# A decoder layer's TensorE given filler matmuls, half the bias transfer, finer last transfers, a shorter root, and x on ScalarE's queue

### What does this kernel compute?

```python
h = rms_norm(x, g_mix_pre)                                  # x: 512 tokens x 2048
c_q, c_kv, k_r, sq, sk, sv = split(h @ w_in)                # 512, 512, 64, 1024, 128, 128 wide
q = up(rms_norm(c_q, g_cq), w_uq)                           # 8 heads, 128 + 64 (rotary)
k_a, v_a = up(rms_norm(c_kv, g_ckv), w_ukv), rope(k_r)      # dense causal attention: out_a
s = sq @ sk * scale + rel_bias[t5_causal_bucket(dist)]      # window of 128, 16 heads
p = exp(s - m); probs = p / (sum(p) + exp(sink - m))        # out_b = probs @ sv
mix = concat(out_a, out_b) @ w_o
x = x + rms_norm(mix, g_mix_post)
h = rms_norm(x, g_ffn_pre)
ff = (silu(h @ w_gate) * (h @ w_up)) @ w_down               # 5632 wide
x = x + rms_norm(ff, g_ffn_post)
```

### What does the change do?

Seven things are changed. ScalarE's queue loads all of x, and SyncE's queue the small constants and then only weights in the first phase. Ahead of the first step TensorE does 11 matmuls of a matrix of ones, and 6 after the output norm's sum; their results are not used. The first step is reordered so that its first eight matmuls need only ScalarE's half of the weights. The bias transfers fill 32 partitions of each head group, 32 elements longer, and ScalarE copies them, shifted, to the other 32 in steps 14 and 15. Sums over the width take 4 matmuls of 256 columns into 4 partial sums, which VectorE adds. All four quarters of the residual are made by VectorE. The last two panels come in pieces (two halves, four quarters), each with a semaphore of its own, and the last root takes one dependent VectorE step less behind ScalarE's root.

```diff
 MLA_SCALE = 1.0 / math.sqrt(NOPE + ROPE)
 SWA_SCALE = 1.0 / math.sqrt(S_DIM)
 BAND = 256
-RUN = (S_HEADS // 2 - 1) * BAND + KEYS
+SHIFT = 32
+RUN = (S_HEADS // 2 - 1) * BAND + KEYS + SHIFT
 MAGIC = 12582912.0
 TWO_PI = 2.0 * math.pi
...
 OPENED = {FIRST - 1: HIGH_SLOTS, N_UQ + 2: [S_KT], N_WO: [S_SP], N_WO + 1: [S_ONCE, S_QA], N_WO + 2: [S_SPT],
           N_WO + 7: [S_ROWS, S_TURNED]}
 X_SEMS = 4
+PIECES = (((0, 2), (2, 2)), ((0, 1), (1, 1), (2, 1), (3, 1)))
 PITCH = P + 8
+BETWEEN = 6
+EARLY = 11
 G_PRE, G_POST, G_FPRE, G_FPOST = 0, KD, 2 * KD, 3 * KD
...
         ang, kk, kh = (sb(n, A + 73 + 2 * i, [P, S]) for i, n in enumerate(("ang", "kk", "kh")))
         mask = sb("mask", A + 70, [P, S])
         sp_flat = sb("sp", A + 72, [P, S_PAIRS * BAND])
-        sp_ = sp_flat[:, :].rearrange("p (s n) -> p s n", s=S_PAIRS)[:, :, 0:KEYS]
+        sp_wide = sp_flat[:, :].rearrange("p (s n) -> p s n", s=S_PAIRS)
+        sp_ = sp_wide[:, :, 0:KEYS]
         c_rows = sb("c_rows", A, [P, KT, LORA])
...
                 elif PLACE[n] in (S_ROWS, S_TURNED):
                     sync.wait_ge(E["oa_mm"], KL)
-                if n == N_ALL - 1:
-                    for half in range(2):
-                        columns = slice(1024 * half, 1024 * half + 1024)
+                if n >= N_ALL - 2:
+                    for c, width in PIECES[n - N_ALL + 2]:
+                        columns = slice(512 * c, 512 * (c + width))
                         sync.dma_start(raw[PLACE[n]][:, columns], w_stream[stream_no(n), 0:P, columns]
-                                       ).then_inc((w_in[PLACE[n]], tail_in)[half], 16)
+                                       ).then_inc(tail_in[n, c] if c else w_in[PLACE[n]], 16)
                 elif n == 0:
                     sync.dma_start(raw[PLACE[n]][:, 0:W1_COLS], w_first[0, :, 0:W1_COLS]).then_inc(w_in[PLACE[n]], 16)
                 elif n == 1:
...
             for k in range(KD):
                 if k == 0:
-                    sync.dma_start(x_raw[:, 0, :], x_t[0, :, 0, :]).then_inc(x_in[0], 16)
-                    load(first_no(0))
-                elif k == 1:
-                    sync.dma_start(x_raw[:, 1, :], x_t[0, :, 1, :]).then_inc(x_second, 16)
-                    load(first_no(1))
-                elif k % 2 == 0:
+                    sync.dma_start(small[:, :], small_in).then_inc(small_ready, 16)
+                if k % 2 == 0 and k >= 2 * X_SEMS:
                     p = k // 2
-                    if p >= X_SEMS:
-                        sync.wait_ge(x_in[p % X_SEMS], 16 * (p // X_SEMS))
-                    sync.dma_start(x_raw[:, k:k + 2, :], x_t[p]).then_inc(x_in[p % X_SEMS], 16)
+                    sync.wait_ge(x_in[p % X_SEMS], 16 * (p // X_SEMS))
+                if k % 2 == 0 or k == 1:
                     load(first_no(k))
                 if k == 1:
                     sync.dma_start(rel_rows[0:NUM_BUCKETS, :], rel_bias).then_inc(rel_ready, 16)
...
                 nc.scalar.activation(ahead, one, func)
-            act.dma_start(small[:, :], small_in).then_inc(small_ready, 16)
+            def x_load(p):
+
+                if p >= X_SEMS:
+                    act.wait_ge(x_in[p % X_SEMS], 16 * (p // X_SEMS))
+                act.dma_start(x_raw[:, 2 * p:2 * p + 2, :], x_t[p]).then_inc(x_in[p % X_SEMS], 16)
+
+            act.dma_start(x_raw[:, 0, :], x_t[0, :, 0, :]).then_inc(x_in[0], 16)
+            act.dma_start(x_raw[:, 1, :], x_t[0, :, 1, :]).then_inc(x_second, 16)
             act.dma_start(pos_i[:, :], positions).then_inc(pos_ready, 16)
+            for p in range(1, X_SEMS):
+                x_load(p)
             act.wait_ge(E["ones_made"], 1)
             ahead_of(ACT.Square)
             act.wait_ge(small_ready, 16)
             for k in range(KD):
                 x_landed(act, k)
+                if k % 2 == 0 and k // 2 + X_SEMS < KD // 2:
+                    x_load(k // 2 + X_SEMS)
                 copy(x_hi[:, k, :], x_raw[:, k, :], small[:, G_PRE + k:G_PRE + k + 1])
                 copy(x_own[:, k, :], x_raw[:, k, WINDOW:KEYS]).then_inc(E["x_kept"], 1)
                 if k >= 3:
...
                     act.wait_ge(E["cos_made"], 1)
                     act.wait_ge(band_moved, 16)
                     for h in range(2):
-                        act.dma_start(sp_flat[T * h:T * h + T, 0:RUN],
+                        act.dma_start(sp_flat[T * h:T * h + SHIFT, 0:RUN],
                                       bass.AP(tensor=band_row.tensor, offset=h * S_PAIRS * BAND,
-                                              ap=[[1, T], [1, RUN]])).then_inc(bias_in, 16)
+                                              ap=[[1, SHIFT], [1, RUN]])).then_inc(bias_in, 16)
+                if k >= 14:
+
+                    h = k - 14
+                    act.wait_ge(bias_in, 32)
+                    copy(sp_[T * h + SHIFT:T * h + T, :, :], sp_wide[T * h:T * h + SHIFT, :, SHIFT:SHIFT + KEYS]
+                         ).then_inc(E["bias_shifted"], 1)
             act.wait_ge(used, FIRST)
             copy(cq_rows[:, :], bank[7][:, :]).then_inc(E["cq_taken"], 1)
...
                            ).then_inc(E["out_gained"], 1)
             dve.wait_ge(E["out_squared"], 4)
             gained(mg[:, 12:16, :], folded(1), G_POST, 12, 4).then_inc(E["out_gained"], 1)
+
+            def token_mean():
+
+                link(nc.vector.tensor_reduce(n_m[:, :], bank[3][:, 0:4 * T].rearrange("p (k t) -> p t k", k=4),
+                                             axis=AX.X, op=ALU.add))
+                ts(n_m[:, :], n_m[:, :], 1.0 / D, EPS, ALU.mult, ALU.add).then_inc(E["out_mean"], 1)
+
             dve.wait_ge(E["out_sum"], 1)
-            ts(n_m[:, :], bank[3][:, 0:T], 1.0 / D, EPS, ALU.mult, ALU.add).then_inc(E["out_mean"], 1)
+            token_mean()
             dve.wait_ge(E["out_root"], 1)
-            inverse_root(n_m[:, :], n_root[:, :], n_y[:, :], n_a[:, :], r_post[:, :]).then_inc(E["norm_made"], 1)
-            dve.wait_ge(E["norm_made"], 1)
+            link(inverse_root(n_m[:, :], n_root[:, :], n_y[:, :], n_a[:, :], r_post[:, :]))
             dve.wait_ge(E["out_gained"], 4)
             def quarter(c):
...
                 link(tt(x1[:, quarter(c), :], mg[:, quarter(c), :], x_own[:, quarter(c), :], ALU.add))
                 gained(x1_g[:, quarter(c), :], x1[:, quarter(c), :], G_FPRE, 4 * c, 4).then_inc(E["x1_gained"], 1)
-            x1_quarter(0)
-            x1_quarter(1)
+            for c in range(4):
+                x1_quarter(c)
             def scale_folded(fg):
                 dve.wait_ge(E["gu_folded"], fg + 1)
...
                         tt(yg[:, c, :], y_group(c), gain_rows[:, c, :], ALU.mult).then_inc(E["y_gained"], 1)
             dve.wait_ge(E["y_summed"], 1)
             ts(y_m, bank[5][:, 0:1], 1.0 / D, EPS, ALU.mult, ALU.add).then_inc(E["y_mean"], 1)
+            dve.wait_ge(E["y_mean"], 1)
+            link(ts(y_half, y_m, -0.5, None, ALU.mult))
             dve.wait_ge(E["y_root"], 1)
-            link(inverse_root(y_m, y_root, y_y, y_a, y_r))
+            link(nc.vector.reciprocal(y_y, y_root))
+            link(stt(y_a, y_y, y_y, y_half, ALU.mult, ALU.mult))
+            link(stt(y_r, y_a, 1.5, y_y, ALU.add, ALU.mult))
             dve.wait_ge(E["y_gained"], 4)
             dve.wait_ge(E["x1_rowed"], 2)
             for b in range(2):
...
                     last = mm(dst[:, T * b:T * b + T], rows[:, P * b:P * b + P], fold_m, True, True)
                 return last
+
+            pe.wait_ge(E["ones_made"], 3)
+            for _ in range(EARLY):
+
+                mm(bank[7][:, 0:2 * P], ones, ones.unsqueeze(1).broadcast_to([P, 2, P]), True, True)
             for k in range(KD):
                 n = first_no(k)
...
                 ckv = (hi[:, 2 * ROPE:2 * ROPE + LORA], lo[:, first_cols(k, ROPE, ROPE + LORA)])
                 skv = (hi[:, 2 * ROPE + LORA:ROPE + W1_COLS], lo[:, first_cols(k, ROPE + LORA, W1_COLS)])
                 pe.wait_ge(E["x_low"], k + 1)
-                pe.wait_ge(w_lo, k + 1)
-                for t in range(KT):
-                    x = [xp[:, k, P * t:P * t + P] for xp in (x_hi, x_lo)]
-                    three(bank[t][:, :], x, ckv, first, last)
-                    if t == 0:
-                        three(bank[5][:, 0:256], x, skv, first, last)
+                if k == 0:
+
+                    outs = [(bank[5][:, 0:256], 0, skv)] + [(bank[t][:, :], t, ckv) for t in range(KT)]
+                    pe.wait_ge(w_hi, 1)
+                    for dst, t, w in outs:
+                        mm(dst, x_hi[:, 0, P * t:P * t + P], w[0], True, False)
+                        mm(dst, x_lo[:, 0, P * t:P * t + P], w[0], False, False)
+                    pe.wait_ge(w_lo, 1)
+                    for dst, t, w in outs:
+                        mm(dst, x_hi[:, 0, P * t:P * t + P], w[1], False, False)
+                else:
+                    pe.wait_ge(w_lo, k + 1)
+                    for t in range(KT):
```

(48 more changed lines are left out.)

### What does the profiler show before the change?

One profiled execution on the slowest core, in us unless ns is written; L12 is line 12 of the kernel. 1 busy time (PEld: TensorE's weight loads), 2 busy tenths in 40 slices (PEclk: granted clock), 3 DMA queues, 4 the chain that ended last, 5 costly groups with the idle time before them and its releaser, 6 DMA issues.

```text
span 574.9 us, 6168 instructions; the slowest of 8 cores (570.7 to 574.9 us)
## 1 busy us (share of the span) xinstructions
PE 474.4 (83%) x2616; PEld 241.0 (42%) x2616; DVE 110.2 (19%) x215; ACT 104.3 (18%) x227; POOL 66.1 (11%) x85
## 2 busy tenths in 40 slices
PE   3999999999999979999999966767767668666564
PEld 3777764454345354444334321212214435333332
DVE  3599815334410041000000000000000000000001
ACT  6455613162212211011111000000000010000000
POOL 2467821011000021000000000000000000000000
PEclk9999999999999998999999999999999999999998
DMA  8999999999999999899999999999999999999992
GB/s 257 332 334 337 296 343 330 343 341 347 339 340 321 341 340 346 269 325 345 339 347 339 341 325 339 336 343 345 341 339 341 331 345 341 344 333 344 331 329 100
DMA packets 27677, 188.27 MB, mean 327 GB/s; under 512 B 3278, under 2 KB 3455, under 8 KB 6402
## 3 DMA queue, kind: packets, MB, share of 16 engines
q1 hardware_dynamic: 27164, 186.53, 96.2%
q10 hardware_dynamic: 486, 1.35, 0.9%
HBM read 187.33 MB, written 0.54 MB: 327 GB/s over the span
## 4 chain that ended last, share of the span: by engine, by line
PE 49%; DMA 42%; DVE 6%; ACT 2%; issue 1%; POOL 0%; SPq 0%; DVEq 0%
PE bank L412 47%; DMA raw<-w_stream 41%; DVE ang L871 1%; DMA raw<-w_first 1%; DVE low L879 1%; DVE x_lo L871 1%; ACT c_rows L595 0%; PE bank L1331 0%; DVE own_x L910 0%; PE bank L1378 0%; PE bank L1248 0%; ACT sp L702 0%; DVE stats L871 0%; DVE kk L871 0%; POOL sp L562 0%
## 5 line engine op out<-in xcount | busy, mean ns | idle before, releaser
L412 PE MATMUL bank<-raw,x_g 128*64 128x512 f32 x704 | 162.8, 606 | 36.5 <-DMA raw<-w_stream 32.4
L412 PE MATMUL bank<-raw,hid 128*64 128x256 f32 x704 | 85.5, 385 | 44.8 <-DMA raw<-w_stream 44.7
L412 PEld LDWEIGHTS bank<-raw,x_g 128*64 128x64 f32 x704 | 48.2, 138 | 141.5 <-issue 94.4
L412 PEld LDWEIGHTS bank<-raw,hid 128*64 128x64 f32 x704 | 48.9, 136 | 80.3 <-DMA raw<-w_stream 45.5
L1126 DVE TENSOR_TENSOR gu<-bank,r_ffn 128x512 f32<-128x512 f32 x11 | 7.6, 692 | 203.4 <-PE bank L412 203.4
L412 PE MATMUL bank<-high,x_hi 128*128 128x512 f32 (+1 forms) x80 | 31.3, 392 | 9.4 <-DVE low L879 9.4
L569 POOL TENSOR_TENSOR hid<-gu,act_h 128x256 f32<-128x256 f32 x11 | 8.0, 726 | 216.8 <-ACT act_h L817 216.8
L412 PE MATMUL bank<-low,x_hi 128*128 128x512 f32 (+1 forms) x80 | 30.8, 385 | 0.0
L412 PE MATMUL bank<-high,x_lo 128*128 128x512 f32 (+1 forms) x80 | 30.6, 382 | 0.0
L412 PE MATMUL bank<-raw,mix 128*64 128x512 f32 x128 | 29.5, 599 | 0.5 <-ACT mix L594 0.5
L594 ACT ACTIVATE g_rows<-bank 128x512 f32<-128x512 f32 x11 | 6.6, 597 | 104.7 <-PE bank L412 104.7
(11 more groups left out here) (225 smaller groups left out, 444.4 us busy)
## 6 DMA issues: line engine op xcount, KB each, us to landing
raw<-w_stream SPq DMA_DIRECT2D x166, 1024.0 KB, 31.4
raw<-w_first SPq DMA_DIRECT2D x7, 832.0 KB, 22.6
x_raw<-x_t SPq DMA_DIRECT2D x7, 512.0 KB, 20.7
raw<-w_stream SPq DMA_DIRECT2D x2, 512.0 KB, 30.8
sp<-band_row ACTq DMA_DIRECT2D x2, 496.0 KB, 12.4
raw<-w_first SPq DMA_DIRECT2D x2, 416.0 KB, 6.1
x_raw<-x_t SPq DMA_DIRECT2D x2, 256.0 KB, 4.5
y_t<-yg SPq DMA_DIRECT2D x1, 256.0 KB, 2.3
```

Source lines behind the costliest of these rows:

```text
L412: return nc.tensor.matmul(out_, lhs, rhs, start=first, stop=last)
```

### How fast was the old version?

| | |
|---|---|
| median of 3 runs | 574.79 us |
| the profiled execution's own time | 576.73 us |
| its span on the slowest core (core 1) | 574.9 us |
| spans of the 8 cores | 570.7 to 574.9 us |
| busy: PE, DVE, ACT, POOL | 474.4, 110.2, 104.3, 66.1 us |
| DMA | 188.27 MB, mean 327 GB/s |
| SyncE's queue (q1) | 186.53 MB |
| the chain that ended last | PE 49%, DMA 42%, DVE 6%, ACT 2% |
| bias transfers | 2 of 496 KB, 12.4 us each to landing |

### Did it help?

The changed kernel takes 569.62 us (median of 6 runs) against 574.82 us, 5.2 us less. The profiled execution of the kernel before was a long one for its kernel (576.73 us against a median of 574.8), the one after a usual one (569.59 us).

A forecast was written before the change was run, and what follows sets the result against it. The prediction took the kernel as bound for most of its span by its DMA engines, at about 341 GB/s (552 us for 188.27 MB). Gains of 3.0 + 1.8 + 0.4 + 0.7 = 5.9 us gave 568.9 us, range 566.0 to 572.0.

The forecast's parts named there:

- the dry stretch: After the output norm, DMA engines run dry for two 10 us stretches, losing about 3.6 us; 3.0 us taken as gain.
- the bias: Bias transfer cut from 992 KB to 504 KB: 1.5 us of transfer plus half of 1.6 us lost; 1.8 us taken.
- TensorE some 5 us earlier in that stage: Around the output norm: TensorE kept at work, wide sums and VectorE freed of GpSimd remove some 5 us of lateness.
- 3 us by warm matmuls at the start: At the kernel's start: warm matmuls perhaps take another 3 us off TensorE's lateness.
- x on its own queue: First 10 us, at 235 GB/s with 3.1 us lost: loading x on a separate queue may give 0.4 us.
- The end: Last panel in quarters saves about 0.5 us, the root one VectorE step of 0.16 us; 0.7 us in the sum.
- The other side: From the start on: late weights and a bias wait delay TensorE, growing the stretch after the norm; about 577 us; slower 0.04.

### Why was the prediction right?

The prediction was 568.9 us with a range of 566.0 to 572.0; 569.62 us lie inside it. Its direction and its sum (5.9 us less forecast, about 5.1 measured) were right, and several of its terms were not. That the sum came so near is in part luck: the terms for the dry stretch and for x's queue were too large, and the one for the bias was too small.

**The main cause: TensorE is early enough behind the output norm that the DMA engines no longer lose time there, and with that the bytes saved earlier count.** The kernel moves 188 MB at about 340 GB/s, and its time changes when the DMA engines do less or wait less. Before, they lost 2.7 us on the mean core at 225 to 255 us, because TensorE was late and SyncE's queue had to wait for it to free buffers (two waits of 12.1 and 8.7 us on the slowest core, 8.9 and 6.9 in the changed kernel). The stage around the norm was changed in three ways: wide sums, all quarters of the residual on VectorE, and six filler matmuls. With that stage changed alone, the loss was gone and the kernel took 1.9 us less (ratio to the kernel before 0.9967). With the halved bias transfer alone it took the same time as before (0.9997, an interval of 0.4 us more to 0.7 us less): the transfers only reached the full buffers sooner, and the loss there grew from 2.7 to 4.0 us. With all the other changes in place the same halving is worth 2.9 us (0.9961 without it, 0.9911 with it). And with the norm's stage alone put back, the changed kernel loses 3.4 us (0.9970) and the stretch costs 3.5 us again. Of the 5.1 us, that gives 1.9 us to the dry stretch, about 1 us to the end, and leaves some 2.2 us, within the intervals of the 2.9 us measured, for the bias and the rest; the bias counts only once the dry stretch is closed. The stage and the bias together, without the rest, were not run.

- *The dry stretch, taken at 3.0 of 3.6 us.* The mechanism was right. The term was too large: it was read from the slowest core, whose stretch moved 261 and 297 GB/s; the mean core lost 2.7 us there, and the stage alone gave 1.9 us. The reading was also too simple: the row with 297 GB/s (240 to 250 us) has a DMA share of 1.01, so the engines were not dry in those 10 us but moved less while busy.
- *TensorE some 5 us earlier in that stage, and 3 us by warm matmuls at the start.* The first came true. On the mean core the first gate product started 2.9 us earlier, 1.3 of that brought from the first phase; the four gate products went from 9.45 to 7.09 us and the sum of squares from 3.79 to 1.99. Without the 1.3 this is 5.8 us. The gate products go with the granted clock: on all 40 cores traced with the new stage, idle for 1.2 us before, they took 7.09 us, and on the 24 with the old one, idle for 4.2 us, 8.43 to 9.82. The three parts of the stage were not run apart. The second came true only in part: the first phase ended at 86.1 us instead of 87.4 on the mean core. With x back on SyncE's queue it ended at 84.4, 3.0 us earlier than before, so what was missing is what x's own queue took. It cost nothing, as the dry stretch closed all the same.
- *The bias, taken at 1.8 us because some of it might turn into waiting.* It was too small for the changed kernel (2.9 us) and too large for the bias by itself (0.2 us, not clear of nothing). The prediction added the terms as if each stood alone; that was its weakest step. What turns into waiting is decided by whether the buffers are full later.
- *x on its own queue, 0.4 us in the first 10 us.* This step failed: the gain that it names is not in the traces. The mean core moved 211 GB/s there before and 210 after. The Trainium skill, in "DMA: Bandwidth & Descriptors", section "Issuing engines are not separate DMA queues", says that transfers started by several engines run on the same 16 DMA engines and that issuing from more of them saves only issue time; the two rates agree. The times alone leave 0.4 us open, as with x back on SyncE's queue the kernel's ratio of 0.9922 can't be told from 0.9911.
- *The end, 0.7 us.* With the last panel in two halves and the root in its old steps again, the kernel loses about 1.0 us (0.9928), so the term was right in kind, and the intervals, which overlap, don't tell 0.7 us from 1.0.
- *The other side, about 577 us: x's queue delays the first weights, ScalarE waits for the bias, and TensorE falls further behind until the dry stretch grows.* Part of its mechanism came about and did no harm. ScalarE did wait for the bias, 3.31 us, before its first shifted copy, as this row of the kernel after shows, and x's queue did take nearly 2 us of TensorE's lead in the first phase; but TensorE kept enough of it, and at 225 to 255 us the mean core lost only 0.1 us.

```profile
71.38 1.49 ACT L581 ACTIVATE sp<-sp 32x1536 f32<-32x1536 f32 x1 [3.31 <-DMA sp<-band_row]
```

The 11 matmuls ahead of the first step and its new order were not run alone.

### What carries over to other kernels?

In a kernel that streams weights through a ring of buffers, look for the stretch where the DMA share falls below 1 while TensorE is busy, and find what made TensorE late before it: until that stretch is closed, bytes saved earlier come back as waiting there. Measure two such changes together as well as alone; here the halved bias was worth nothing clear of noise alone, and 2.9 us with the other changes. Read such losses from the mean of the cores, not from the slowest, and where the DMA share is 1 read the GB/s beside it.

### What was not expected?

The DMA engines don't finish the stream together. In the kernel before, core 1, the last weights come at a share that falls over some 5 us to 0.06, one engine of 16 (columns as in the tables by stretch: length, engines, clock, DMA share, GB/s):

```profile
562.00:564.00 2.00, 1.58 (x16) 0.77 (x12) 0.00 (x0) 0.00 (x0) 0.00 (x0) 1.00 0.39 160
564.00:566.00 2.00, 1.12 (x10) 0.77 (x12) 0.00 (x0) 0.00 (x0) 0.00 (x0) 1.00 0.12 49
566.00:568.00 2.00, 2.00 (x22) 1.33 (x20) 0.00 (x0) 0.00 (x0) 0.00 (x0) 1.00 0.06 20
```

In the kernel after, core 3, it is shorter, and TensorE works through it without a long wait:

```profile
556.00:558.00 2.00, 2.00 (x22) 1.32 (x20) 0.00 (x0) 0.00 (x0) 0.00 (x0) 1.00 0.79 308
558.00:560.00 2.00, 1.95 (x18) 0.99 (x16) 0.00 (x0) 0.00 (x0) 0.00 (x0) 1.00 0.25 96
560.00:562.00 2.00, 1.71 (x12) 0.40 (x8) 0.00 (x0) 0.25 (x1) 0.00 (x0) 1.00 0.04 15
```

Most bytes of the last panels are there well before their last share lands, and a panel counts as landed only with that share. Whether the finer pieces themselves shorten this end is not shown. From the last half microsecond at a share of 0.85 to the last landing, the mean core takes 4.3 us before and 3.4 after, but 2.9 to 5.1 us in the three other kernels with the finer pieces and 4.1 to 5.2 in the three others with the old ones.
